# Opening modulation weights behind the first x tile, modulation pieces evicted at once, sample pool sums on Pool

**Trace summary.** The page is one execution under the profiler, slowest core; times in us unless marked ns, Lnnn a source line. Parts: engine busy times, 40 slices in busy tenths (PEclk is TensorE's granted clock), DMA queues, the critical chain, the costliest instruction groups (busy, mean ns, idle before and its releaser), DMA issues.

```text
span 1540.4 us, 26482 instructions; the slowest of 8 cores (1534.2 to 1540.4 us)
## 1 busy us (share of the span) xinstructions
PE 1431.2 (93%) x9294; PEld 748.5 (49%) x9294; DVE 1035.8 (67%) x1067; ACT 796.6 (52%) x970; POOL 325.3 (21%) x773
## 2 busy tenths in 40 slices
PE   2668978999999999999999999999999999999996
PEld 1334533445555544454456566544554544444444
DVE  1556546658579776858855534666767977867886
ACT  3345144457456555736555525546737663765452
POOL 2112111223222222222212102012212221212210
PEclk9989989999999999999999999999999999999998
DMA  9968546555657845455644822655544544445623
GB/s 211 206 131 137 88 68 110 98 91 98 118 87 116 146 74 89 83 90 96 109 74 70 145 49 40 104 82 86 88 69 82 86 73 80 82 69 121 138 44 110
DMA packets 62246, 151.67 MB, mean 98 GB/s; under 512 B 12962, under 2 KB 27938, under 8 KB 61604
## 3 DMA queue, kind: packets, MB, share of 16 engines
q0 software_dynamic: 33984, 120.34, 48.7%
q1 hardware_dynamic: 28132, 29.64, 6.2%
HBM read 252.42 MB, written 17.85 MB: 175 GB/s over the span
## 4 chain that ended last, share of the span: by engine, by line
PE 80%; DVE 7%; ACT 5%; issue 4%; DMA 3%; POOL 0%; DVEq 0%; SPq 0%; ACTq 0%; POOLq 0%
PE pp L382 73%; PE pS L382 5%; DVE Y L404 2%; DMA xa<-xp 2%; PE pN L382 2%; ACT ha L401 2%; ACT Y L401 2%; ACT E L401 1%; DVE Y L408 1%; DVE R L408 1%; DVE bg L404 1%; DMA R<-stp 1%; ACT hb L401 1%; DVE ha L404 1%; DVE xb L404 1%
## 5 line engine op out<-in xcount | busy, mean ns | idle before, releaser
L404 DVE SCALAR_TENSOR_TENSOR Y<-E,par_t,Y 128x1184 f32<-128x1184 f32 (+1 forms) x368 | 502.5, 1367 | 256.0 <-ACT Y L401 226.2
L382 PE MATMUL pp<-ha,wsl 128*128 128x512 bf16 (+1 forms) x1840 | 423.8, 381 | 2.2 <-DVE xa L404 0.8
L382 PE MATMUL pp<-R,wsl 128*128 128x512 bf16 (+2 forms) x1928 | 421.0, 375 | 1.4 <-ACT rstd L401 1.0
L382 PE MATMUL pp<-hb,wsl 128*128 128x512 bf16 x1792 | 403.5, 384 | 6.2 <-DVE xb L404 5.6
L401 ACT ACTIVATE E<-pp 128x1024 f32<-128x1024 f32 x192 | 196.4, 1024 | 329.2 <-PE pp L382 319.8
L382 PEld LDWEIGHTS pp<-R,wsl 128*128 128x128 bf16 x1928 | 185.3, 98 | 213.4 <-issue 2.3
L382 PEld LDWEIGHTS pp<-hb,wsl 128*128 128x128 bf16 x1792 | 175.5, 99 | 219.2 <-issue 18.6
L401 ACT ACTIVATE Y<-E,par_t 128x1184 f32<-128x1184 f32 (+1 forms) x184 | 240.6, 1307 | 65.8 <-DVE E L408 21.1
L382 PEld LDWEIGHTS pp<-ha,wsl 128*128 128x128 bf16 x1840 | 175.7, 99 | 192.4 <-issue 10.8
L411 POOL COPY cffn<-E 128x2 f32<-128x2 f32 x176 | 78.7, 447 | 442.0 <-ACT E L401 442.0
L408 DVE TENSOR_TENSOR R<-Y 128x1184 bf16<-128x1184 f32 (+1 forms) x86 | 112.2, 1304 | 5.2 <-ACT Y L401 5.1
(11 more groups left out here) (110 smaller groups left out, 984.9 us busy)
## 6 DMA issues: line engine op xcount, KB each, us to landing
wsl<-ffn_up POOLq DMA_DIRECT2D x88, 512.0 KB, 5.4
wsl<-w_ada POOLq DMA_DIRECT2D x48, 512.0 KB, 8.3
wsl<-ffn_down POOLq DMA_DIRECT2D x32, 448.0 KB, 5.1
wsl<-w_in POOLq DMA_DIRECT2D x16, 512.0 KB, 10.1
wsl<-w_out POOLq DMA_DIRECT2D x16, 512.0 KB, 7.4
wsl<-ffn_down POOLq DMA_DIRECT2D x16, 512.0 KB, 5.4
wsl<-w_uv POOLq DMA_DIRECT2D x16, 512.0 KB, 6.7
o_ffn_s<-E SPq DMA_DIRECT2D x88, 80.0 KB, 4.7
```

Source lines behind the costliest of these rows:

```text
L382: add("pe", lambda e, l=l, r=r, i=i: e.matmul(out_ap, lhsT=l, rhs=r, start=(start and i == 0), stop=(stop and i == n - 1)), reads=rk, writ ...
L404: add("dve", lambda e: e.scalar_tensor_tensor(out=out, in0=in0, scalar=scalar, in1=in1, op0=op0, op1=op1), reads=reads, writes=writes)
```

**Old kernel.**

- time, median of 3: 1544.66 us (1543.51 to 1544.83)
- the profiled execution's own time: 1542.21 us
- its span, slowest core: 1540.4 us
- PE busy: 1431.2 us (93%)
- DVE busy: 1035.8 us (67%)
- ACT busy: 796.6 us (52%)
- POOL busy: 325.3 us (21%)
- chain that ended last: PE 80%, DVE 7%, ACT 5%, issue 4%, DMA 3%

**Computes.**

```python
mod = jax.nn.silu(c) @ w_ada[l] + b_ada[l]              # (B, 6D)
sh1, sc1, g1, sh2, sc2, g2 = [m[:, None, :] for m in jnp.split(mod, N_MOD, axis=-1)]
h = rmsnorm(x, norm_mix[l]) * (1 + sc1) + sh1
...
# even layer: pool mixer, windows 2, 4, 8, 16
ext = jnp.concatenate([prev.astype(a.dtype), a], axis=1)  # 15 carried rows before the new ones
s = end[..., sl] - cs[:, POOL_BUF + 1 - w:POOL_BUF + 1 - w + L, sl]   # sliding sum of w rows
d = s / cnt - a
...
y = rmsnorm(x, norm_final)
```

**Change tried.**

- In the opening, the loads of modulation slots 0 to 5 of layer 0 read the key of the first x tile, so that they are issued when it has landed; the slots' first issue moves to the end of `setup`, and the second x tile is loaded ahead of the sample x.
- A modulation piece no longer yields between its matmuls and its eviction; none is started while the statistics of a norm run, and at most one in a `pump`. In the first mixer they start at half of the stage, not at a quarter. The norm's `rstd_pow` follows its sums directly.
- The second x tile's scalings go between the opening's modulation pieces, and the samples' scaling behind them.
- The samples' sliding sums of the pool groups run on Pool.
- In the last 128 columns of the final norm, ScalarE multiplies x by the norm weight while the row scale is being made, and two wide multiplications replace eight.

```diff
+            rd = [("x", 0, 0, 0)] if kind == "ada" and spec[1] == 0 and spec[2] < 6 else []
...
             add("pool", lambda e, s=s, src=src, n=n: e.dma_start(out=wsl[s][:, 0:n], in_=src),
-                writes=[("w", s)], dma=True)
+                reads=rd, writes=[("w", s)], dma=True)
...
         f = (BG["c"] / c - BG["s0"]) / (0.97 - BG["s0"])
-        for _ in range(2 if BG["sdone"] + 3 < m * f else 1):
-            if BG["sdone"] < m * f and not (BG["lock"] and BG["sdone"] % 2 == 0):
-                bg_sub("side", "sdone")
+        if BG["sdone"] < m * f and not BG["lock"]:
+            bg_sub("side", "sdone")
...
             sums(st, ti)
+        rstd_pow(0, 9 if st.samp else 8)
         yield
-        yield
-        rstd_pow(0, 9 if st.samp else 8)
         yield
         yield
         yield
...
         W.free(slot)
-        yield
         c = 2 * s
...
-                    tt(n3[:, :, 0:lns - w], c3[:, :, 0:lns - w], c3[:, :, w:lns], ALU.add, ck, nk_)
+                    tt(n3[:, :, 0:lns - w], c3[:, :, 0:lns - w], c3[:, :, w:lns], ALU.add, ck, nk_, eng="pool")
...
         seg_sums(2)
+        for k in range(8):
+            act(bgs_v[:, k, :], xseg(st, k, 896, 128), AF.Copy, xK(st, k, 1) + ["par"], [("bg", k // 4)],
+                scale=par(P_NFIN + k))
...
         for hh in range(2):
-            for k, c0, n, rs_ap, rkeys in fq[hh * 4:hh * 4 + 4]:
-                stt(o3[:, k, :], xseg(st, k, c0, n), par(P_NFIN + k), rs_ap, ALU.mult, ALU.mult,
-                    xK(st, k, 1) + rkeys + ["par"], [ks[hh]] + (ks[2:] if hh == 0 else []))
-            store(yp_d[:, hh * 4:hh * 4 + 4, 1920:2048], o3[:, hh * 4:hh * 4 + 4, :], [ks[hh]])
+            kk = slice(hh * 4, hh * 4 + 4)
+            tt(o3[:, kk, :], bgs_v[:, kk, :], rs_ap.unsqueeze(1).to_broadcast([128, 4, 128]), ALU.mult,
+               [("bg", hh)] + rkeys, [ks[hh]] + (ks[2:] if hh == 0 else []))
+            store(yp_d[:, kk, 1920:2048], o3[:, kk, :], [ks[hh]])
...
         load_x(A_, 0)
+        load_x(A_, 1)
         load(xs_t[:, :, :], xs_d[:, :, :], [("x", 0, k, 2) for k in range(8)])
-        load_x(A_, 1)
-        W.tick()
...
             pset(rc_t[:, t:t + 1], 1.0 / (t + 1), [("rc", t)])
+        W.tick()
...
-        scale_x(1)
-        tt(bgs_v, xs_t[:, :, :], rst(2).unsqueeze(1).to_broadcast([128, 8, 128]), ALU.mult,
-           [("x", 0, k, 2) for k in range(8)] + [("rstd", 2)], bgk01)
+        scale_x(1, (0, 1))
         adas(3, 4)
         open_get()
         for q in range(4):
+            ks = (2 * q, 2 * q + 1)
             adas(4 + q, 5 + q)
             for ti in range(2):
-                for k in (2 * q, 2 * q + 1):
+                for k in ks:
                     affine(ti, k, "act" if k % 2 == 0 else "dve")
+                if ti == 0 and q < 3:
+                    scale_x(1, (2 * q + 2, 2 * q + 3))
             if q >= 1:
                 open_k(A_, (2 * q - 2, 2 * q - 1))
+        tt(bgs_v, xs_t[:, :, :], rst(2).unsqueeze(1).to_broadcast([128, 8, 128]), ALU.mult,
+           [("x", 0, k, 2) for k in range(8)] + [("rstd", 2)], bgk01)
...
-        bg_stage("m0A", [g_idle(16)] + norm_gens(B_, 0), ada_gens(0, 8, 18), True, 0.25)
+        bg_stage("m0A", [g_idle(16)] + norm_gens(B_, 0), ada_gens(0, 8, 18), True, 0.5)
```

More of the change, by code:

```diff
@@ L1285, in ffn @@
         o3 = o.rearrange("p (k n) -> p k n", n=128)
+        rs_ap, rkeys = fq[0][3], fq[0][4]
         for hh in range(2):
-            for k, c0, n, rs_ap, rkeys in fq[hh * 4:hh * 4 + 4]:
-                stt(o3[:, k, :], xseg(st, k, c0, n), par(P_NFIN + k), rs_ap, ALU.mult, ALU.mult,
-                    xK(st, k, 1) + rkeys + ["par"], [ks[hh]] + (ks[2:] if hh == 0 else []))
-            store(yp_d[:, hh * 4:hh * 4 + 4, 1920:2048], o3[:, hh * 4:hh * 4 + 4, :], [ks[hh]])
+            kk = slice(hh * 4, hh * 4 + 4)
+            tt(o3[:, kk, :], bgs_v[:, kk, :], rs_ap.unsqueeze(1).to_broadcast([128, 4, 128]), ALU.mult,
+               [("bg", hh)] + rkeys, [ks[hh]] + (ks[2:] if hh == 0 else []))
+            store(yp_d[:, kk, 1920:2048], o3[:, kk, :], [ks[hh]])
     def load_x(st, ti, reads=()):
@@ L1331, in xrK, with scale_x @@
             return [("x", 1, k, ti)]
-        def scale_x(ti):
+        def scale_x(ti, ks=range(8)):
             off = ti * 512
-            for k in range(8):
+            for k in ks:
                 tt(xr[:, ti, k, :], xseg(A_, k, off, 512), rst(ti), ALU.mult, xK(A_, k, ti) + [("rstd", ti)], xrK(k, ti))
```

**Outcome.** Faster: a run takes 0.97% less time than it did.

| | before | after |
|---|---|---|
| median of 20 runs | 1544.83 us | 1527.1 us |
| ratio, after over before (95% interval) | | 0.9903 (0.9882 to 0.9925) |
| mean, without the runs with slowed cores | 1543.6 us | 1526.2 us |
| the profiled execution's own time | 1542.21 us | 1524.53 us |
| its span, slowest core | 1540.4 us (core 0) | 1522.8 us (core 7) |

The change makes the kernel 1.1% faster, 17.5 us on the means.

The account below looks back on a forecast made before the run. The change was taken to act mainly in the opening, where transfers set the pace, though PE is 93% busy overall. 7 - 1.5 + 4 + 1 + 1 = 11.5 us off 1544.66, some lost later: 1534.5 us, range 1526 to 1543.

Parts of the forecast that it names:

- Modulation pieces evicted at once ... I count 1 us: First mixer: immediate eviction and a later start free early transfers; the 7.68 us weight wait may shrink or move; 1 us.
- The opening: Before the pool mixer: x tiles land near 11 and 21 us, ahead of modulation weights; pool mixer 7 us earlier.
- slower load of the pool state: End of the opening: the 10.97 us state load has more transfers packed behind it; 1 to 2 us given back.
- The sums on Pool: Pool groups: ten sliding sums of 0.51 us leave VectorE and run beside the long sums; 4 of 5 us stay.
- The late start of the pieces: First mixer: modulation pieces started later free its early transfers; counted within a 1 us gain shared with immediate eviction.
- the strongest way to slower: First mixer's second half: ten pieces meet weights late, six 3 us waits plus lost opening gain; about 1550 us, slower 0.07.
- The tail: End of the kernel: two VectorE steps of about 0.75 us replace eight of 0.34 us; 1 us gained.

**Why the prediction was partly right.**

The forecast was faster, 1534.5 us with a range of 1526 to 1543; the median was 1527.1 us, and the direction and the range held. The sum, 11.5 us of gain, was not made of the right terms.

**The main cause.** The gain of the whole change, 17.5 us, is as large as that of two edits in the pacing of background work: a modulation piece is evicted from its bank in the same step in which it is matmul'ed, and the read of the statistics' sums follows the sums directly. With these two alone on the kernel before, it took 1526.4 us, 17.8 less; with all the rest of the change and without them it took 1540.9 us, 3.3 less. The rest holds a gain and a loss that cancel each other: with the late start of the pieces alone taken back, the kernel took 1518.7 us (two runs), 24.9 less than before, so that the rest is worth 7 us beside the two edits, and the late start costs as much. Before, an eviction of 0.19 us stood on VectorE behind the long pool sums of B's mixer and held the bank into which the statistics' sums are written: PE waited 6.48 us, then 2.23 us for the row scale, and ran for a time at half its clock. B's mixer fell from 104.6 to 90.9 us.

**The step that failed: "Modulation pieces evicted at once ... I count 1 us", and no term at all for the power (`rstd_pow`) directly behind its sums.** The two took 13.7 us from B's mixer. Singly on the kernel before, the eviction (with the rule of at most one piece in a `pump`, which goes with it) was worth 9.5 us and the move of `rstd_pow` 2.7; together they were worth 17.8. I looked for the effect in A's mixer only, where it was on transfers, and did not follow the bank pN through the later stages. The wait was in the trace of before, with its releaser named as the eviction.

**The opening: 7 us forecast, 4.1 us at the first pool group.** The first tile was to land near 11 us and landed at 13.4 (before, 17.5): it took 11.4 us from its issue, not under 8. Two small loads (322 KB) stand ahead of it in the same queue, and the rate was 148 GB/s from 2 to 6 us, and 308 from there to the landing, not 276 throughout. The second tile was to land near 21 and landed at 19.8; so far the mechanism held. But PE works in order, and piece 0's matmuls stand in front of the first tile's sums. Their weights were now issued at 14.03 us and there at 24.66, so that the second tile's squares began at 31.71 and not at 32.05: the earlier x bought 0.3 us. The 5 us on this core are those of VectorE's scalings, moved from in front of the modulation pieces to between them, a move that I had named but not given its price; then the weights hold PE again, those of piece 5 landing at 44.4 us. The last weights of the opening, which the forecast had near 45 us, landed at 50.3 (before, 50.0), and so left less to win than 7 us. The 1 to 2 us that I gave back for a slower load of the pool state did not come: it took 9.99 us, before 10.97.

**The sums on Pool: 4 us forecast, at most 1.5 us.** With only these sums put back on VectorE the kernel took 1526.5 us, as with the full change (1526.2), and the pool groups 1.5 us more. The durations were right (0.51 us each on VectorE), but in parallel they were not free: Pool and VectorE slowed each other, as shown below.

**The late start of the pieces: forecast as part of a gain, it costs 7 us.** I had written it down as the strongest way to slower, with late weights in the second half of the first mixer. Just this happened, alongside the gain elsewhere: the DMA engines idled for 20 us (share 0.02) and were then full for 40, and PE waited for modulation weights five times, 8.0 us in all, where it had waited once for 1.9. With the start moved back to a quarter, the mean span of the cores was 1513.9 us and not 1520.8, and A's output projection had already started 7.1 us earlier.

**The tail: 1 us forecast, 1.6 us measured** from the last read of the sums to the end.

So the total was near by luck: the 10 us that the forecast located in the first 160 us were cancelled there, and a gain of 13.7 us that it did not see took their place.

**What to carry to other kernels.**

Where matmuls of several jobs share one PSUM bank, the reader of the bank belongs in the program directly behind the writer; one step later it can stand behind microseconds of unrelated work on its engine, and the next user of the bank waits for all of it. Look for a long wait whose releaser is a very short instruction, and ask what that instruction stood behind.

Priority given to one transfer is worth only what the engines behind it can use: first look which instruction stands in front of the work that the data is for. And when background loads are moved later, look at the DMA share between: a stretch near zero followed by one near full is time given away.

Two waits in a row are to be removed together. Singly the eviction in the step of its matmuls and the read directly behind the sums gave 9.5 and 2.7 us, together 17.8.

**What the runs showed of the hardware.**

Pool and VectorE slow each other when both read two operands from SBUF. In the kernel after, on core 0, Pool's timeline and VectorE's at the same time:

```profile
65.74 2.52 POOL L409 TENSOR_TENSOR R<-R 128x352 f32<-128x352 f32 x2
...
72.62 0.77 POOL L409 TENSOR_TENSOR R<-R 128x352 f32<-128x352 f32 x1
```

```profile
65.77 0.76 DVE L409 TENSOR_TENSOR Y<-fix,E 128x1 bf16<-128x1 f32 x1
...
67.78 1.57 DVE L409 TENSOR_TENSOR Y<-Y 128x1036 f32<-128x1036 f32 x1
...
72.70 3.45 DVE L409 TENSOR_TENSOR Y<-Y 128x1036 f32<-128x1036 f32 x2
```

The same one-column instruction in the kernel before:

```profile
71.37 0.16 DVE L408 TENSOR_TENSOR Y<-fix,E 128x1 bf16<-128x1 f32 x1
```

The VectorE instruction on one column takes 0.76 us beside Pool's sum and took 0.16 us before; the one on 1036 columns takes 1.57 us and otherwise 1.24. Two of Pool's sums take 2.52 us together. The one that starts at 72.62, just ahead of VectorE's next, takes 0.77, and then it is VectorE's two that take 3.45 us, where two take 2.58 us alone (at 199.92 in the kernel before). The Trainium skill ("SBUF — State Buffer", section "Who interferes with whom") says that a VectorE instruction with two SBUF inputs contends with a Pool instruction that reads SBUF, and that the second to start waits for the first; the one-column instruction, about as long as a whole sum of Pool, agrees.

A wait of PE can be paid for twice. With the eviction alone moved, the 4.29 us wait in front of the 16 broadcasts was followed by a granted clock of 0.50, and they took 3.75 us; where PE had not stopped they took 1.95, and in the kernel before, behind a wait of 2.23 us, 2.02.
